# Value pages and decay scores two to four items earlier, and the last two value panels between the weightings of activations, in a decoder-layer kernel

## What was changed

The order of the items changes to v0 at item 30, qr 18, v1, qr 19, v2 to v5 (34 to 37), xt 0 (38), v6, v7 (39, 40), xt 1 (41); gv and everything behind keep their places. The value pages are used at items 32 to 39 instead of 35 to 45, and the steps of the decay scores and of the softmax move up by one to four items. The transposes of the first weighting follow v6, those of the second gv 0. The buffer of `y_a` and `y_b` becomes a slot for gv 7 instead of gv 4; the buffer of the pages for out 4 instead of out 8. `z` moves from the buffer of the high parts of the panels into the buffers of the pages and of `late_pages`, in two halves, and `mem_raw` takes its place there. The weightings write banks 3, 5 and 4 of PSUM instead of 0, 1 and 3.

```diff
-    out += some("qr", 17, 18) + some("v", 0, 8) + some("qr", 18, 20) + some("xt", 0, 2) + some("gv", 0, 8)
+    out += [("qr", 17), ("v", 0), ("qr", 18), ("v", 1), ("qr", 19)] + some("v", 2, 6)
+    out += [("xt", 0), ("v", 6), ("v", 7), ("xt", 1)] + some("gv", 0, 8)
...
-SUM_STEPS, EXP_STEPS, DECAY_STEPS, SCORE_STEPS, WEIGHT_STEPS = (29, 31, 33, 36), (30, 32, 35, 37), (31, 35, 36, 37), (34, 35, 36, 38), (35, 36, 37, 39)
+SUM_STEPS, EXP_STEPS, DECAY_STEPS, SCORE_STEPS, WEIGHT_STEPS = (29, 31, 33, 35), (30, 32, 34, 36), (31, 33, 35, 36), (32, 34, 35, 36), (33, 35, 36, 37)
...
-KEY_STEPS, VALUE_STEPS = [17 + 13 * j // PAGES for j in range(PAGES)], (35, 36, 37, 39, 40, 41, 43, 45)
-MEM_STEPS = (OUT0, OUT0 + 1, OUT0 + 2, OUT0 + 3)
+KEY_STEPS, VALUE_STEPS = [17 + 13 * j // PAGES for j in range(PAGES)], range(32, 32 + PAGES // 2)
+MEM_STEPS = range(OUT0 - 3, OUT0 + 1)
...
-JOINS = {POS["gv", 4]: (SLOTS + 1, (("yt_ps", 6),)), POS["out", 8]: (SLOTS, (("x_split", 6), ("mem_sq", 2))),
+JOINS = {POS["gv", 7]: (SLOTS + 1, (("yt_ps", 6),)), POS["out", 4]: (SLOTS, (("w_used", POS["gv", 5] + 1),)),
...
-    pages, mem_raw = tile("pages", PG0, 2, H * P), tile("mem_raw", PG0, 2, C // 4, MEM)
+    pages = tile("pages", PG0, 2, H * P)
...
-    whi, z = tile("whi", WHI0, HIS, ITEM, dt=f32r), tile("z", WHI0, C, GH * ROWS)
+    whi, mem_raw = tile("whi", WHI0, HIS, ITEM, dt=f32r), tile("mem_raw", WHI0, 2, C // 4, MEM)
...
+    z_parts = [tile(f"z{q}", off, C // 2, GH * ROWS) for q, off in enumerate((PG0, TK0))]
...
-            for i in (1, 0):
-                pool.wait_ge(S("fox_o" if i else "vp_used"), 1 if i else PAGES // 2)
+            for i in range(2):
+                pool.wait_ge(S("fox_o" if i else "w_used"), 1 if i else V_END)
...
-                    act.activation(y_a[:, n % 2, :], bank[n % 2][:, :], copy).then_inc(S("y_sb"), 1)
+                    act.activation(y_a[:, n % 2, :], bank[3 + 2 * (n % 2)][:, :], copy).then_inc(S("y_sb"), 1)
...
-                if w in (XT0 + 1, XT0 + 2):
-                    weighted_blocks(w - XT0 - 1)
+                if w == XT0 + 2:
+                    dve.wait_ge(S("vp_used"), PAGES // 2)
...
+                    weighted_blocks(0)
+                elif w == XT1 + 2:
+                    weighted_blocks(1)
...
-                if w in (XT0 + 1, XT0 + 2):
-                    if w == XT0 + 1:
-                        pe.wait_ge(S("pt_sb"), 1)
-                        pe.wait_ge(S("vt_sb"), H)
-                    turn_weighted(w - XT0 - 1)
+                if w in (XT0 + 1, XT1 + 1):
+                    turn_weighted((XT0 + 1, XT1 + 1).index(w))
```

More of the change, by code:

```diff
@@ L84 @@
 TURNS = [POS[p] + (1 if p[0] == "mv" else 2) for p in VALUE_PANELS[:-1]]
-SUM_STEPS, EXP_STEPS, DECAY_STEPS, SCORE_STEPS, WEIGHT_STEPS = (29, 31, 33, 36), (30, 32, 35, 37), (31, 35, 36, 37), (34, 35, 36, 38), (35, 36, 37, 39)
+SUM_STEPS, EXP_STEPS, DECAY_STEPS, SCORE_STEPS, WEIGHT_STEPS = (29, 31, 33, 35), (30, 32, 34, 36), (31, 33, 35, 36), (32, 34, 35, 36), (33, 35, 36, 37)
 GV_ITEMS = [(0, 0), (1, 0), (0, 1), (1, 1), (2, 0), (3, 0), (2, 1), (3, 1)]
-XT0, GV0_ = POS["xt", 0], POS["gv", 0]
+XT0, XT1, GV0_, V_END = POS["xt", 0], POS["xt", 1], POS["gv", 0], POS["v", H - 1] + 1
 ROWS, SHARE = 49, 16
 OUT0, XQ0, MV0, XO0, GU0, DN0 = POS["out", 0], POS["xq", 0], POS["mv", 0], POS["xo", 0], POS["gu", 0], POS["dn", 0]
-KEY_STEPS, VALUE_STEPS = [17 + 13 * j // PAGES for j in range(PAGES)], (35, 36, 37, 39, 40, 41, 43, 45)
-MEM_STEPS = (OUT0, OUT0 + 1, OUT0 + 2, OUT0 + 3)
-JOINS = {POS["gv", 4]: (SLOTS + 1, (("yt_ps", 6),)), POS["out", 8]: (SLOTS, (("x_split", 6), ("mem_sq", 2))),
+KEY_STEPS, VALUE_STEPS = [17 + 13 * j // PAGES for j in range(PAGES)], range(32, 32 + PAGES // 2)
+MEM_STEPS = range(OUT0 - 3, OUT0 + 1)
+JOINS = {POS["gv", 7]: (SLOTS + 1, (("yt_ps", 6),)), POS["out", 4]: (SLOTS, (("w_used", POS["gv", 5] + 1),)),
          POS["out", 9]: (SLOTS + 2, (("stp_out", 16), ("ogt_ps", 1))), POS["out", 10]: (SLOTS + 4, (("s_dec", GH),)),
@@ L229, in build @@
     PG0, GV0 = place(2 * H * P * 4), place(2 * GH * DV * 4)
-    pages, mem_raw = tile("pages", PG0, 2, H * P), tile("mem_raw", PG0, 2, C // 4, MEM)
+    pages = tile("pages", PG0, 2, H * P)
     WHI0 = place(HIS * ITEM * 4)
-    whi, z = tile("whi", WHI0, HIS, ITEM, dt=f32r), tile("z", WHI0, C, GH * ROWS)
-    z4 = z.rearrange("p b (h r) -> p b h r", h=GH)
+    whi, mem_raw = tile("whi", WHI0, HIS, ITEM, dt=f32r), tile("mem_raw", WHI0, 2, C // 4, MEM)
     X0 = place(2 * C * T * 4)
@@ L259, in build @@
     qb, late_pages, v_heads = tile("qb", TK0, H * P), tile("late_pages", TK0, 2, H * P), tile("v_heads", TK0 + 2 * H * P * 4, 4, P)
+    z_parts = [tile(f"z{q}", off, C // 2, GH * ROWS) for q, off in enumerate((PG0, TK0))]
+    z4 = [part.rearrange("p b (h r) -> p b h r", h=GH) for part in z_parts]
     xq_tmp, y_tmp = tile("xq_tmp", TK0, 512, parts=O), tile("y_tmp", TK0, 4, 512, parts=O)
@@ L409, in load @@
                     sp.wait_ge(S(name), value)
-                source = io["x_tm"][ORDER[w][1]] if ORDER[w][0] == "xt" else io["weights"][w - 2 * (w > XT0)]
+                source = io["x_tm"][ORDER[w][1]] if ORDER[w][0] == "xt" else io["weights"][w - (w > XT0) - (w > XT1)]
                 sp.dma_start(raws[slot_of(w)], source).then_inc(S(arrival(w)[0]), 16)
@@ L528, in cast @@
                 act.wait_ge(S(arrival(w)[0]), arrival(w)[1])
-                if ORDER[w] == ("mk", 0):
-                    act.wait_ge(S("w_used"), OUT0)
+                if ORDER[w] == ("mk", 1):
+                    act.wait_ge(S("x_split"), 6)
                 elif p >= HIS:
@@ L604, in take_weighted @@
                     act.wait_ge(S("yt_ps"), 3)
-                act.activation(y_b, bank[3][:, :], copy).then_inc(S("y_sb"), 1)
+                act.activation(y_b, bank[4][:, :], copy).then_inc(S("y_sb"), 1)
             def gv_low(h):
@@ L632, in memory_hi @@
                 if q == 0:
-                    act.wait_ge(S("w_used"), OUT0)
+                    act.wait_ge(S("w_used"), V_END)
                 act.wait_ge(S(f"mem_in{q // 2}"), 16)
@@ L681, in prompt_turn @@
                     ins.then_inc(S("s0_dec"), 1)
-                elif w == 35:
-                    softmax(0)
-                elif w == 34:
+                elif w == 32:
                     act.wait_ge(S("s_sub"), 1)
@@ L687, in prompt_turn @@
                     act.activation(w_new, w_new, ACT.Exp).then_inc(S("p_ready"), 1)
-                elif w == 40:
-                    take_pt(0, bank[5])
+                    softmax(0)
                 elif w == 38:
+                    take_pt(0, bank[2])
+                elif w == 34:
                     softmax_scale(0)
                 elif w == 44:
+                    act.wait_ge(S("z"), 1)
                     act.wait_ge(S("fox_o"), 1)
@@ L696, in prompt_turn @@
                     head_decay(EXP_STEPS.index(w))
-                if w in (XT0, XT0 + 1):
-                    take_weighted(w - XT0)
+                if w in (XT0, XT1):
+                    take_weighted((XT0, XT1).index(w))
                 for h in range(GH):
@@ L862, in weighted_blocks @@
                     gains4 = gains[:, G_MIX, 4 * n:4 * n + 4].rearrange("p (a b c) -> p a b c", b=1, c=1).broadcast_to([P, 4, GH, OWN])
-                    tt(z4[:, 4 * n:4 * n + 4, :, 0:OWN], bank[4 + n % 2][:, :].rearrange("p (s h t) -> p s h t", s=4, h=GH), gains4, ALU.mult
+                    tt(z4[i][:, 4 * (n % 2):4 * (n % 2) + 4, :, 0:OWN], bank[3 + 2 * (n % 2)][:, :].rearrange("p (s h t) -> p s h t", s=4, h=GH), gains4, ALU.mult
                        ).then_inc(S("z"), 1)
@@ L866, in weighted_blocks @@
                 for n in (2 * i, 2 * i + 1):
-                    src = bank[6][:, :].rearrange("p (s c h t) -> p s c h t", s=4, c=2, h=GH)[:, :, n % 2]
+                    src = bank[4][:, :].rearrange("p (s c h t) -> p s c h t", s=4, c=2, h=GH)[:, :, n % 2]
                     gains4 = gains[:, G_MIX, 4 * n:4 * n + 4].rearrange("p (a b c) -> p a b c", b=1, c=1).broadcast_to([P, 4, GH, SHARE])
-                    ins = tt(z4[:, 4 * n:4 * n + 4, :, OWN:OWN + SHARE], src, gains4, ALU.mult)
+                    ins = tt(z4[i][:, 4 * (n % 2):4 * (n % 2) + 4, :, OWN:OWN + SHARE], src, gains4, ALU.mult)
                 ins.then_inc(S("z"), 1)
@@ L952, in prompt_turn @@
                     queries((w - 4) // 8)
-                elif w == 42:
+                elif w == 36:
                     queries(4)
@@ L989, in prompt_turn @@
                             key_page(j)
[L990 to L994, removed]
+                if w == 33:
                     softmax_sum(0)
@@ L1000, in prompt_turn @@
                     dve.tensor_reduce(pm, s_raw.rearrange("p j h -> p h j"), AX.X, ALU.max).then_inc(S("pm"), 1)
-                elif w == 31:
+                elif w == 30:
                     dve.wait_ge(S("pm_ps"), 1)
@@ L1004, in prompt_turn @@
```

(66 more changed lines are left out.)

## The computation

```python
def mixer_inputs(h, w_in, ...):          # one projection: fox q, k, v, forget; gla q, k, v, r, gate
    z = h @ w_in
def fox_sample(q, k_new, v_new, logf_new, k_past, v_past, logf_past):
    s_past = einsum(q, k_past) * scale + cq + tail;  s_new = ...
    p = softmax(concat([s_past, s_new]))
    return einsum(p[..., :P], v_past) + einsum(p[..., P:], v_new)
def gla_chunk(S0, q, k, v, g):
    A = sum(q[:, :, None] * k[:, None] * decay, -1)
    o = einsum(A, v) + einsum(q * exp(b), S0)
    S_new = exp(b_last) * S0 + einsum(k * exp(b_last - b), v)
# layer: x += cat(o_fox, o_gla) @ w_out;  x += cross_attn(rmsnorm(x), mem @ w_k, mem @ w_v);  x += swiglu(rmsnorm(x))
```

## Baseline

| what | before |
|---|---|
| median of three runs | 815.61 us |
| the profiled execution | 814.5 us |
| its span, slowest core (of 8: 800.9 to 812.6 us) | 812.6 us |
| TensorE matmul busy | 620.1 us (76%) |
| VectorE, ScalarE, GpSimd busy | 194.7, 145.0, 52.7 us |
| read from HBM | 249.62 MB, 309 GB/s over the span |
| chain that ended last | DMA 57%, PE 36%, DVE 3% |

### Profiler output for the unedited kernel

The page is one execution under the profiler, slowest core; times in us unless marked ns, Lnnn a source line. Parts: engine busy times, 40 slices in busy tenths (PEclk is TensorE's granted clock), DMA queues, the critical chain, the costliest instruction groups (busy, mean ns, idle before and its releaser), DMA issues.

```text
span 812.6 us, 8241 instructions; the slowest of 8 cores (800.9 to 812.6 us)
## 1 busy us (share of the span) xinstructions
PE 620.1 (76%) x3569; PEld 312.8 (38%) x3569; DVE 194.7 (24%) x322; ACT 145.0 (18%) x220; POOL 52.7 (6%) x50
## 2 busy tenths in 40 slices
PE   1899999999989775989998666666666666566662
PEld 0666786898835332567732111111111111111110
DVE  3423598945222142246010000000000000000003
ACT  5413342422120242034120000000000000000002
POOL 1100234220121000000000000000000000000000
PEclk9899999999999995999899999999999999999997
DMA  8999999894686999899999999999999999999990
GB/s 250 316 332 339 335 325 315 302 227 142 208 284 196 329 342 334 291 332 344 345 327 342 345 345 348 326 342 347 344 334 338 346 341 339 328 345 344 348 335 24
DMA packets 38333, 251.44 MB, mean 309 GB/s; under 512 B 4653, under 2 KB 4797, under 8 KB 10454
## 3 DMA queue, kind: packets, MB, share of 16 engines
q1 hardware_dynamic: 32634, 230.70, 83.9%
q0 software_dynamic: 5376, 19.95, 7.9%
q10 hardware_dynamic: 288, 0.27, 0.1%
HBM read 249.62 MB, written 1.28 MB: 309 GB/s over the span
## 4 chain that ended last, share of the span: by engine, by line
DMA 57%; PE 36%; DVE 3%; ACT 1%; issue 1%; SPq 1%; POOL 0%; ACTq 0%; DVEq 0%
DMA raw<-weights_dram 55%; PE bank L1168 7%; PE bank L1169 6%; PE bank L1170 6%; PE bank L1138 4%; PE bank L1147 2%; PE bank L1153 2%; DMA late_pages<-vc_dram,idx 2%; DVE lo L780 1%; PE bank L1384 1%; PE bank L1214 1%; ACT whi L533 1%; DVE x_tok L888 1%; PE bank L1181 1%; SPq L415 1%
## 5 line engine op out<-in xcount | busy, mean ns | idle before, releaser
L1147 PE MATMUL bank<-raw,xa 128*34 128x512 f32 x704 | 169.0, 609 | 80.6 <-DMA raw<-weights_dram 80.6
L1153 PE MATMUL bank<-raw,hid_t 128*34 128x512 f32 x352 | 85.5, 609 | 46.5 <-DMA raw<-weights_dram 46.5
L1147 PEld LDWEIGHTS bank<-raw,xa 128*34 128x34 f32 x704 | 37.0, 113 | 203.8 <-DMA raw<-weights_dram 140.7
L1168 PE MATMUL bank<-xh,whi 128*128 128x258 f32 x320 | 96.3, 301 | 11.4 <-DVE lo L780 11.4
L1170 PE MATMUL bank<-xh,lo 128*128 128x258 f32 x320 | 93.6, 292 | 0.0
L1169 PE MATMUL bank<-xl,whi 128*128 128x258 f32 x320 | 93.5, 292 | 0.0
L780 DVE TENSOR_TENSOR lo<-raw,whi 128x2048 fp32r<-128x2048 f32 x28 | 64.1, 2288 | 50.4 <-ACT whi L533 50.4
L533 ACT ACTIVATE whi<-raw 128x2048 fp32r<-128x2048 f32 x28 | 53.5, 1912 | 106.3 <-DMA raw<-weights_dram 91.2
L1168 PEld LDWEIGHTS bank<-xh,whi 128*128 128x128 f32 x320 | 64.1, 200 | 19.5 <-DVE lo L780 13.8
L1101 DVE SCALAR_TENSOR_TENSOR hid<-bank,tk,gate 34x512 f32<-34x512 f32 x11 | 8.3, 752 | 244.3 <-ACT gate L747 244.3
L1169 PEld LDWEIGHTS bank<-xl,whi 128*128 128x128 f32 x320 | 64.2, 200 | 0.1
(11 more groups left out here) (281 smaller groups left out, 521.8 us busy)
## 6 DMA issues: line engine op xcount, KB each, us to landing
raw<-weights_dram SPq DMA_DIRECT2D x212, 1024.0 KB, 32.0
x_raw<-x_fm_dram SPq DMA_DIRECT2D x4, 516.0 KB, 9.9
raw<-x_tm_dram SPq DMA_DIRECT2D x2, 1024.0 KB, 6.3
cc<-cc_dram SPq DMA_DIRECT2D x1, 1161.0 KB, 12.1
mem_more<-mem_fm_dram POOLq DMA_DIRECT2D x1, 1024.0 KB, 12.0
mem_raw<-mem_fm_dram POOLq DMA_DIRECT2D x1, 1024.0 KB, 11.2
s<-s_dram SPq DMA_DIRECT2D x1, 512.0 KB, 13.6
o_sts_dram<-s POOLq DMA_DIRECT2D x1, 512.0 KB, 9.9
```

The costliest lines, as they stand in the source:

```text
L1147: last = mm(out[HALVES[t], :], xa[:, 2 * i + j, :], raw[:, 512 * b:512 * b + 512], start=i == 0 and j == 0, stop=i == 7 and j == 1)
L1153: last = mm(wide(banks, n), stationary, raws[slot_of(w)][:, 512 * n:512 * n + 512], start=first, stop=final)
L1168: mm(out, whi[:, hs, cols], th[:, b, 0:n], start=b == 0, stop=False)
```

## A guess before measuring

The prediction took TensorE to set the pace where the change acts and the loads behind about 255 us. It summed 9.1 + 4.8 - 3 = 10.9 us won, so 804.7 us, between 799 and 811 us.

## Timing with the edit

Change in run time: +1.1%.

| what | before | after |
|---|---|---|
| median, same chip | 816.0 us | 825.59 us |
| ratio, 95% interval | 1 | 1.0113 [1.0093, 1.0133] |
| profiled execution | 814.5 us | 825.2 us |
| its slowest core's span | 812.6 us | 823.4 us |
| mean span of the 8 cores | 808.3 us | 814.3 us |

The kernel became slower by 9.6 us where 10.9 us less were forecast. Every core of the profiled execution became longer, by 2.7 to 13.1 us. In some executions the cores of one die run at a lower granted clock and take some per cent longer; the ratios leave these executions out and the medians don't.

What follows compares the result with a forecast made beforehand.

Steps and rivals of the forecast that it cites:

- 4.8 us of old waits: Where TensorE sets the pace: its waits of 2.9 us for page pairs and 1.9 us for first scores go, all counted.
- I put 3 us for new waits of TensorE: Page pairs wanted at every step, also behind qr 19 and xt 0, and decay products between closer panels: 3 us lost.
- TensorE sets the pace up to about 255 us, the loads behind: TensorE busy 60.43 of 62.3 us from 160 to 222.3 us; behind about 255 us DMA share 0.99.
- 9.1 us for the loads that no longer stand behind gv 4: From 222.3 to 254.8 us DMA engines idle 9.1 us; gv 4 to gv 6 now flow, all counted as won.
- The strongest way to slower: Gathered pages late at most of eight steps: 24 us less 13.9 us won, about 826 us; chance of slower 0.08.

## Review

### Why the prediction was wrong

- **The cause.** The change makes TensorE end the second weighting of activations later, by 14.4 us on the mean of the cores (its last matmul starts at 256.9 instead of 242.5 us), and the loads that the ring hands out behind it come later with it. The forecast had it about 2 us earlier (4.8 us of old waits gone, 3 us of new ones). That such a delay passes to the end was measured by a kernel that only repeated those matmuls: 11.1 us later there, 11.3 us longer in all.
- **The step that failed: "I put 3 us for new waits of TensorE".** On the slowest core the waits from 163 us to the end of the second weighting are 10.9 us, where they were 4.8 us before. Pages wanted at every step come late by 3.4 and 1.7 us. Two waits are on every core: 2.6 us before the second weighting, since its PSUM banks are emptied by VectorE only behind the eviction of the panel between, and 2.0 us before the last head's scores, since ScalarE's exponentials stand behind its copies. Both can be read from the code: the new bank numbers make the second weighting wait for `z`, and the closer steps put the exponential into the step whose copies wait for TensorE. With these two taken away by the order of work on VectorE and ScalarE alone, the changed kernel was 6.4 us shorter (1.001 instead of 1.0087 of the kernel before).
- **Right: TensorE sets the pace up to about 255 us, the loads behind.** It was the ground of the sum, and it turned against the forecast: what delays TensorE there counts in full.
- **Right in kind, too large: 9.1 us for the loads that no longer stand behind gv 4.** With the buffer of `y_a` and `y_b` given to gv 7 instead of gv 4, and nothing else changed, the kernel before took 819.87 instead of 825.15 us, 5.0 us less by the ratio of 0.9939. From 222.3 to 254.8 us the share of busy DMA time rose from 0.72 to 0.84 (core 2), not to 1, as most slots of the ring still come free behind panels, for which the issuer waited 98.3 us in that kernel (slowest core). The forecast also read that stretch as one in which only value pages and stores move; the queue of the weights moved 3.15 of 7.29 MB in it before, and 5.15 of 8.54 MB with the buffer given to gv 7. Giving the buffer back to gv 4 in the changed kernel made it slower, by 5.6 us between the medians and by 1.3% between the ratios (1.0221 against 1.0087).
- **Right but small: 4.8 us of old waits.** The 2.9 us for pages and the 1.9 us for the first scores did go. They were counted as a gain by themselves, while others took their place.
- **Left out of the sum: the clock.** Over that stretch the slowest core's granted clock was 0.91 instead of 0.96, 5.6 us as an estimate. All cores show it: from 200 us to the last matmul of the second weighting the mean of the eight was 0.93 instead of 0.99. Part of it may hang on the new waits: with the two taken away it was 0.98 instead of 0.92 on the mean of six cores.
- **Left out of the sum: work that moves ahead of the weighting's end.** The value pages are used three to six items earlier, so three weighings of page pairs now stand ahead of it, and with them the transposes of the first weighting and a turn of queries: about 4 us net. They are in the 14.4 us, but that they cost time is not shown: what left the far side of that point is missing there. From the last matmul of the second weighting to the end the changed kernel took 557.4 us on the mean of the cores instead of 565.8, 8.4 us less, and the freed loads were worth 5.0 us by themselves.
- **The strongest way to slower** named late pages, 3 us at each of eight steps, 826 us. The time came out there by luck, the reason did not hold: the trace has two page waits, 5.1 us together, on the slowest core, and less on the others.
- Together, in the profiled executions and on the mean of the cores: 14.4 us later at that point and 8.4 us less behind it make 6.0 us more; the slowest core's span grew by 10.8 us and the median by 9.6 us. Which part of the 14.4 us each wait, the clock and the moved work had was measured only for the two waits that were taken away; for the rest it is read from traces.

### What to carry to other kernels

When one engine sets the pace of a stretch and a ring of buffers hands its delay on to the loads, sum up everything that this engine does and waits for up to the point where the regime changes, for both orders; what a freed transfer wins is lost again if that point moves back. Work that crosses the point is counted on both sides of it: it is not yet a loss. For every operation that is moved up, follow its inputs through the program order of each engine: a copy or an eviction that stands ahead of it and needs the pacing engine's last result turns the overlap into a wait. Changed bank or buffer numbers are such inputs too.

### What the runs showed of the hardware

- A short wait of TensorE can cost more than its length. In the kernel after, a wait of 2.0 us of the slowest core ends at 218.9 us. Of the scores that follow, the last group of four matmuls takes 0.97 us where it takes 0.55 us at 209.2 us, and the granted clock is at the lower of its two levels (0.50, 1.2 instead of 2.4 GHz) until about 225 us. Of the waits of 1.9 us and more that the slowest core shows, several are followed by such a fall within 2 us: those that end at 143.1 and 193.9 us before, and at 193.4 and 218.9 us after. It does not always follow: behind the 2.6 us wait the first eight matmuls of the second weighting took 5.37 us on core 2 and 3.67 us on core 7, there at a granted clock of 1.00. The Trainium skill, "TensorE: Matmul & The Clock Gate", section "What's actually happening", tells of a gate set by how busy the engine has been recently; the trace agrees in that each of these four falls stands behind idle time, of 1.9 to 3.4 us.
- Gathered pages can take long to land. In the kernel after, a pair issued at 176.0 us was awaited for 15.99 us on core 2. The gathers into that buffer took 4.6 to 16.0 us there (median 7.0) and 4.2 to 13.7 us (median 6.7) in the kernel before. The Trainium skill, "Trainium Kernel Development and Optimization", section "Key Constraints", says that transfers issued from the sync, scalar and GpSimd queues run on the same 16 DMA engines and interleave; no run here separated the two queues.
